# A hybrid decoder trunk on eight cores: the first tap of the width-3 convolution made by ScalarE in place of VectorE

## What was changed

ScalarE makes the first tap (ub times a weight of its channel, into cc). It does so ahead of everything that the loop does for the last tile: in a round's order after the gates of the tiles before, and before the evictions of gc and of the last tile's gates. It waits there for the whole of ub. VectorE's second tap waits for it by a new semaphore; its own first tap is gone.

```diff
@@ -214,6 +214,7 @@
         a_c4 = sem("conv4_state")
         a_lq = sem("sumsq_ready")
         a_ln = sem("scaled_block")
+        a_v0 = sem("conv3_tap0")
 
         d_par = sem("derived_dve")
         d_own = sem("dve_order")
@@ -462,6 +463,13 @@
                     done = 0
                     gcr = runs(h, "gc", c)
                     for t in range(NT[odd]):
+                        if t == NT[odd] - 1:
+
+                            e.wait_ge(ev["ch"], EV[(h, "ch", c, NT[odd] - 1)])
+                            e.wait_ge(g_h3, s + 1)
+                            VW = W if odd else UPAD - 2
+                            e.activation(out=cc[:, 0:VW], in_=ub[:, 0:VW], func=AF.Copy,
+                                         scale=par(l, 16, c)).then_inc(a_v0, 1)
                         for kind, buf, db in (("ga", ta, 0), ("gx", tx, 1)):
                             n = GI[(h, kind, c, t)]
                             while done < len(gcr) and gcr[done][0] < n:
@@ -645,10 +653,11 @@
                     e.wait_ge(ev["ch"], EV[(h, "ch", c, NT[odd] - 1)])
                     e.wait_ge(g_h3, s + 1)
                     VW = W if odd else UPAD - 2
-                    after(e.tensor_scalar(out=cc[:, 0:VW], in0=ub[:, 0:VW], scalar1=par(l, 16, c), scalar2=None,
-                                          op0=ALU.mult))
                     for k in (1, 2):
-                        ordered()
+                        if k == 1:
+                            e.wait_ge(a_v0, s + 1)
+                        else:
+                            ordered()
                         ins = e.scalar_tensor_tensor(out=cc[:, 0:VW], in0=ub[:, k:k + VW],
                                                      scalar=par(l, 16 + k, c), in1=cc[:, 0:VW], op0=ALU.mult,
                                                      op1=ALU.add)
```

## The program it belongs to

```python
def _causal_dwconv(buf, u, w):
    width = w.shape[0]
    T = u.shape[1]
    up = jnp.concatenate([buf.astype(u.dtype), u], axis=1)
    y = up[:, 0:T] * w[0]
    for k in range(1, width):
        y = y + up[:, k:k + T] * w[k]
    return y, up[:, T:]

def _layer(...):
    z = x @ w_in + b_in
    xr, gr, cb, cc, ch, gc, g_rnn, g_conv = jnp.split(z, SPLITS, axis=-1)
    xr_c, c4_new = _causal_dwconv(c4_buf, xr, conv4_w)
    xr_c = xr_c + conv4_b
    hs, hT = _rglru(xr_c, h0, reset, w_rg_a, b_rg_a, w_rg_x, b_rg_x, rg_lambda)
    y_rnn = (hs * jax.nn.silu(gr)) @ w_rnn_out
    v, c3_new = _causal_dwconv(c3_buf, cc * ch, conv3_w)
    y_conv = (cb * v * jax.nn.silu(gc)) @ w_conv_out
    m = jax.nn.sigmoid(g_rnn) * y_rnn + jax.nn.sigmoid(g_conv) * y_conv
    out = m @ w_out
    x = _layernorm(ALPHA * x + out, ln_g, ln_b)
    return x, hT, c4_new, c3_new
```

## Baseline

| | before |
|---|---|
| median of 3 runs | 2784.22 us (2782.39 to 2784.47) |
| the profiled execution | 2783.49 us; span of its slowest core 2781.7 us |
| TensorE matmul busy | 2661.4 us (96%) |
| VectorE busy | 1683.0 us (61%) |
| ScalarE busy | 1351.2 us (49%) |
| GpSimd busy | 1040.0 us (37%) |
| granted clock of the cores | 0.991 to 0.993 |
| first tap on VectorE (L648), 64 of them | 770 / 2330 / 2733 ns (min / median / max) |
| TensorE idle until the residual of VectorE (L552) | 31.5 us in 21 waits |
| ScalarE idle before the eviction of gc (L470), one round of an odd half | 2.40 us, until TensorE |

### One profiled run, no edit

One profiled execution on the slowest core, in us unless ns is written; L12 is line 12 of the kernel. 1 busy time (PEld: TensorE's weight loads), 2 busy tenths in 40 slices (PEclk: granted clock), 3 DMA queues, 4 the chain that ended last, 5 costly groups with the idle time before them and its releaser, 6 DMA issues.

```text
span 2781.7 us, 41272 instructions; the slowest of 8 cores (2776.2 to 2781.7 us)
## 1 busy us (share of the span) xinstructions
PE 2661.4 (96%) x14057; PEld 1387.1 (50%) x14208; DVE 1683.0 (61%) x1574; ACT 1351.2 (49%) x1562; POOL 1040.0 (37%) x1239
## 2 busy tenths in 40 slices
PE   6999999999999999999999999999999999999995
PEld 2444455555444455556544445555644444555562
DVE  3774277833788248772488625786258852687525
ACT  3662266721666236752366514765137641567312
POOL 2220045510465306541065422563125650365302
PEclk9999999999999999999999999999999999999997
DMA  8836335572456834566246591645716568244513
GB/s 148 133 70 105 60 68 105 102 140 49 79 101 125 165 68 84 116 116 113 42 91 118 105 184 36 119 84 106 125 33 123 100 131 148 54 90 101 112 32 114
DMA packets 129849, 277.85 MB, mean 100 GB/s; under 512 B 61808, under 2 KB 66928, under 8 KB 129136
## 3 DMA queue, kind: packets, MB, share of 16 engines
q0 software_dynamic: 54336, 182.74, 39.9%
q1 hardware_dynamic: 75312, 92.47, 12.4%
HBM read 407.19 MB, written 37.32 MB: 160 GB/s over the span
## 4 chain that ended last, share of the span: by engine, by line
PE 80%; DVE 7%; issue 5%; ACT 4%; POOL 1%; DMA 1%; DVEq 0%; ACTq 0%; POOLq 0%; SPq 0%
PE ps L298 73%; PE ps L324 5%; DVE xc L608 3%; PE ps L311 2%; DVE tx L580 1%; DVE xblk L552 1%; DMA xb_a<-xch 1%; DVE tx L573 1%; ACT xr L413 1%; ACT xc L437 1%; DVE pb L595 1%; ACT xo L389 0%; ACT av L482 0%; ACT L482 0%; ACT ta L484 0%
## 5 line engine op out<-in xcount | busy, mean ns | idle before, releaser
L298 PE MATMUL ps<-xb_b,wring 128*128 128x384 bf16 x6144 | 1019.2, 326 | 1.1 <-DVE ub L630 1.1
L298 PE MATMUL ps<-xb_a,wring 128*128 128x512 bf16 x4009 | 903.7, 381 | 65.9 <-DVE xblk L552 31.5
L298 PEld LDWEIGHTS ps<-xb_b,wring 128*128 128x128 bf16 x6144 | 598.9, 98 | 404.0 <-issue 5.6
L298 PEld LDWEIGHTS ps<-xb_a,wring 128*128 128x128 bf16 x4096 | 399.6, 98 | 554.0 <-issue 82.8
L608 DVE SCALAR_TENSOR_TENSOR xc<-xr,parT,xc 128x1072 f32<-128x1072 bf16 (+1 forms) x192 | 264.2, 1376 | 275.7 <-ACT xc L439 144.4
L740 POOL DMA_DIRECT2D wring<-wall x319 | 183.8, 585 | 492.2 <-PE ps L298 448.6
L298 PE MATMUL ps<-pb,wring 128*128 128x384 bf16 (+1 forms) x1272 | 247.0, 349 | 4.9 <-DVE pb L595 3.7
L298 PE MATMUL ps<-qb,wring 128*128 128x384 bf16 (+1 forms) x1268 | 245.1, 347 | 0.6
L778 POOL TENSOR_SCALAR stat<-stat 128x1 f32<-128x1 f32 x68 | 24.0, 353 | 592.6 <-ACT xo L389 592.6
L324 PE MATMUL ps<-wo,mb 128*128 128x512 bf16 x1044 | 239.5, 382 | 5.9 <-DVE mb L704 3.6
L699 DVE SCALAR_TENSOR_TENSOR cc<-cc,ps 128x1024 f32<-128x1024 f32 (+3 forms) x36 | 41.8, 1162 | 262.6 <-PE ps L298 262.6
(11 more groups left out here) (98 smaller groups left out, 2999.8 us busy)
## 6 DMA issues: line engine op xcount, KB each, us to landing
wring<-wall POOLq DMA_DIRECT2D x319, 512.0 KB, 10.4
xres<-xblk SPq DMA_DIRECT2D x51, 512.0 KB, 3.0
xblk<-xres SPq DMA_DIRECT2D x51, 512.0 KB, 6.6
xblk<-xtok SPq DMA_DIRECT2D x17, 512.0 KB, 6.4
y<-xblk SPq DMA_DIRECT2D x17, 512.0 KB, 2.8
wo<-wout POOLq DMA_DIRECT2D x16, 512.0 KB, 22.3
gbt<-gb SPq DMA_DIRECT2D x4, 1024.0 KB, 38.8
xb_b<-xch POOLq DMA_DIRECT2D x3, 768.0 KB, 21.5
```

The costliest lines, as they stand in the source:

```text
L298: ins = e.matmul(ps[:, n % 8, 0:N], wring[:, un % NSLOT, half, k, :], src[:, k, t * N:(t + 1) * N], start=(k == 0), stop=(k == NCH - 1))
```

## Forecast, written ahead of the run

TensorE, busy for 96% of the span, was taken as the bound, so only its waits count: seven first-half rounds add about 10 us, the first round perhaps one more, elsewhere nothing; forecast 2794.5 us, range 2786 to 2799 us.

## Measured

New time over old: 1.0025, so close to no change.

The changed kernel takes 2790.7 us (median of 14 runs) against 2783.2 us of the kernel before; the ratio is 1.0025, with an interval from 1.0015 to 1.0034. So it is slower by about 7 us (4 to 10 us by the interval). Runs in which the cores of a die had a lower granted clock (4 of 14 of the changed kernel and 3 of 14 of the kernel before, each over 4% longer) are left out of the ratios, and where two neighbouring cores alone had it (0.81 from 240 to 350 us in two profiled executions, some 25 us longer) the text goes by the other six cores and by the runs without it.

What follows compares the result with a forecast made beforehand.

Steps and rivals of the forecast that it cites:

- The loop has no slack in the first half: First-half rounds: ScalarE-VectorE loop, closed by TensorE with two waits in each of seven rounds, 8.3 us; lengthening it lengthens the time.
- The first round: First round of the first half: may add one more us to the about 10 us of the seven rounds.
- The price of one round: First-half round: hand-over about 0.2 us plus tap about 1.1 us; gc eviction starts 1.4 to 1.5 us later.
- Elsewhere the tap is free: Later even halves: tap fits with 1 us to spare; odd halves: idle 2.40 us ahead of gc holds it; no cost.
- Nothing comes back: VectorE loses 64 taps of 2.33 us (median) but then waits for ScalarE's gx and xr, so no time is gained.
- The rival named ahead: Residual: lighter VectorE arrives earlier, half of TensorE's 31.5 us in 21 waits returns; about 2779 us; over 0.2% faster 0.05.

## Review

### Why the prediction was right on the direction and one of its steps missed

The main cause: in the first half, the only one without output blocks, the time of a round is set by a loop through ScalarE and VectorE, and the new tap stands in it. With ScalarE's tap in place a round there takes 24.42 us and not 23.04 us, which made 10.0 us over the half. With the tap given back to VectorE in this half alone, the first half took 311.1 us in place of 322.8 us and the whole 2778.7 us; with the tap on ScalarE in this half alone, TensorE's wait for the converted convolution was the whole 12.7 us of the changed kernel, against 4.3 us before.

**The loop has no slack in the first half.** The forecast read this from two short waits of TensorE in each of seven rounds, and it held. The wait for the converted convolution, 0.56 us in each round before, grew to 1.94 us, by the whole 1.38 us. ScalarE's part of the loop, from its first gate eviction to the end of the next convolution's input, grew from 12.25 to 13.63 us; VectorE's part stayed at 10.8 us. The forecast let TensorE close the loop; the rows show that the two engines carry it by themselves and TensorE follows, which does not change the sum. From the first waited gates of the half to its first output projection 157.8 us went by before (66.69 to 224.45) and 167.5 us after (67.98 to 235.44), so the rounds cost 9.7 us; the forecast said about 10 us for seven rounds. The first round, which has no recurrence of a round before it, cost 0.3 us more (22.45 to 22.76 us from its gates to the next ones), where the forecast allowed one.

**The price of one round.** The forecast was 1.4 to 1.5 us: a hand-over of 0.2 us and a tap of about 1.1 us, priced by another instruction over 1024 columns. The forecast took the 0.2 us from no row; measured were an idle 0.21 us, a tap of 1.17 us over 1056 columns, and 1.38 us a round. With a tap of 64 columns the round was longer by 0.55 us, so the columns make 0.83 us of it, and a short instruction with the idle before it the remaining 0.55 us.

**Elsewhere the tap is free.** In the later even halves the residual of an output block holds TensorE back, gc is ready later, and ScalarE had 3.58 us of idle ahead of it; after the tap 1.05 us were left. In the odd halves the forecast went by one round with 2.40 us of idle; in some others it was 1.1 us or less, and there the tap ran over. The conclusion held in those rounds by luck, since TensorE did not wait for what came late: with the tap on ScalarE in all halves but the first, no half was longer than before, though VectorE waited 99.6 us for ScalarE's taps.

**"Nothing comes back" was the step that failed.** This is the step which said that VectorE, rid of 64 taps, would only wait for ScalarE. The forecast was 2794.5 us, some 10 us over the 2784.2 us that the kernel before had then; the time was 2790.7 us against 2783.2 us. So 1.0 us of the distance is the base, and most of the rest is this step. The change took 113 us of work from VectorE, and for that as such the traces show no gain. But the fifth half fell from 329.5 to 326.3 us. In the kernel before, VectorE paused 0.46 us within a convolution of that half, at the same instruction on all cores; GpSimd's and VectorE's work then overlapped in another way, a copy of 16 columns took 2.00 us in place of 0.77 us, TensorE waited 3.55 us for the residual in place of about 1.47 us, and its granted clock was 0.50 for the 3 us behind that. The kernel before with nothing but four one-column memsets added to VectorE's stream lost the pause at that place and had the half at 326.1 us. With the tap on ScalarE in the first half only, VectorE had its full work in the fifth half, and it took 326.2 us. So moving the stream is enough, and a lighter VectorE is not needed for it; in the changed kernel both came together. Added up, 10.0 us in the rounds of the first half less 3.2 us in the fifth is 6.8 us, within the 4 to 10 us of the interval; the medians differ by 7.5 us.

**The rival named ahead**, that a lighter VectorE would come to the residual earlier and save TensorE half of 31.5 us of waits, didn't happen: the waits went from 31.5 to 29.4 us, and the 2.1 us are the one long wait. In most other rounds TensorE waits 1.4 to 1.5 us in both kernels. VectorE makes the residual behind a convolution for whose input it stood idle until ScalarE brought it (3.61 us in the fifth half's last round), so the residual hangs on ScalarE's chain.

### What to carry to other kernels

Before work is moved from a busy engine to an idle one, ask per stage in whose chain the new instruction will stand: an idle share of half the span says nothing where an engine runs from one wait straight through a chain that releases the next round. The place to look is the row just behind the insertion: an idle interval there that TensorE ends pays for the instruction (3.58 us here). Where the engine has no such idle (gc in the first half), what follows comes later by all of it; whether the time grows by it is told by TensorE's waits, as in the first half (0.56 to 1.94 us), or not, as in the odd halves. Look at several rounds, since one is not all. And a part of a few us in a difference can come from where the instruction stream happens to pause; a kernel with a few instructions added that do nothing of use shows how much of a result is that.

### What the runs showed of the hardware

- VectorE paused 0.45 to 0.54 us, three to nine times in a kernel, between two instructions where it waited for no other engine. The pauses stood at the same instructions on all eight cores, and four instructions added at the start moved them to others. In the stream as the trace records it they lie multiples of 128 places apart (in three kernels one pause stands one place further), in each of the six kernels; the closest are 128 apart, as 1724 and 1852 in the kernel before. The Trainium skill, "Runtime: NRT & Kernel Launch", section "Instruction fetch mechanics", says that an engine's instruction memory is refilled in blocks of 256 instructions and that crossing a block is mostly hidden. Pauses at fixed places fit edges of blocks that aren't hidden, but the measured step is 128 and not 256, and by the trace it is 128 that counts here; no run shows the fetch itself, so this cause is not shown.
- One such pause of 0.46 us cost 3.2 to 3.4 us in the end, since it changed how GpSimd's and VectorE's instructions met. The halves with the other pauses of that kernel took at most 0.4 us more than in the changed kernel. VectorE's first tap took 0.77 us where GpSimd had no large operation (first half) and 2.47 us beside GpSimd's addition over 1024 columns (at 725.74 us in the kernel before). The Trainium skill, "GPSIMD Engine Reference", section "1. Specifications", says that GpSimd shares its SBUF interfaces with VectorE, with contention against VectorE's instructions in a 2-port performance mode or with two SBUF inputs. The tap reads one tensor from SBUF, so only the first kind could be meant; the two durations agree with contention, and no run shows the mode. Taking that slow instruction away from VectorE gained nothing here, as VectorE wasn't what the round waited for.
- ScalarE's scaled copy of bf16 into f32, with a scale for each partition, took 1.17 us for 1056 columns and 0.35 us for 64, and it stood between Tanh and Silu with no table load of its own (none stands in the rows from 169.21 to 171.77 us of the changed kernel).
